# One-hot rows with gates: two operations over eight tokens in place of eight operations over one token

**Trace summary.** One profiled execution on the slowest core, in us unless ns is written; L12 is line 12 of the kernel. 1 busy time (PEld: TensorE's weight loads), 2 busy tenths in 40 slices (PEclk: granted clock), 3 DMA queues, 4 the chain that ended last, 5 costly groups with the idle time before them and its releaser, 6 DMA issues.

```text
span 3498.4 us, 41120 instructions
## 1 busy us (share of the span) xinstructions
PE 3240.8 (93%) x14740; PEld 2662.9 (76%) x14740; DVE 1955.3 (56%) x3719; ACT 1089.1 (31%) x1496; POOL 1966.4 (56%) x1568
## 2 busy tenths in 40 slices
PE   7999899999999998898999998888788799999997
PEld 6588787888888885687888887766676578888885
DVE  2511318991000015113179996776777589898888
ACT  2532223333222235122223333333333233233321
POOL 3044345565444467785775666776677555554553
PEclk9999899999999999898999999989889899999998
DMA  4022237777777740232299998999989999999995
GB/s 162 16 90 96 84 102 255 242 241 241 241 241 241 262 161 1 97 96 86 83 357 373 367 365 315 347 359 351 349 333 340 336 363 387 370 369 381 373 376 208
DMA packets 302663, 879.75 MB, mean 251 GB/s; under 512 B 44689, under 2 KB 77969, under 8 KB 299921
## 3 DMA queue, kind: packets, MB, share of 16 engines
q1 hardware_dynamic: 211216, 604.46, 49.4%
q0 software_dynamic: 91264, 272.96, 21.3%
HBM read 701.11 MB, written 176.16 MB: 251 GB/s over the span
## 4 chain that ended last, share of the span: by engine, by line
PE 67%; POOL 13%; DMA 7%; DVE 6%; issue 5%; DVEq 1%; ACT 1%; POOLq 0%; SPq 0%; ACTq 0%
PE ps L1142 22%; PE ps L1144 22%; PE ps L1143 22%; POOL value L723 7%; DMA v_row<-in_v_rows,row_i 6%; POOL v_row L759 5%; DVE acc L829 1%; DVE hot_row L1093 1%; PE ps L1320 1%; DVE hot_col L1091 1%; POOL w_lo L693 1%; POOL u_lo L693 1%; ACT probs L511 0%; DVE resid L788 0%; DMA g_in<-g_dram 0%
## 5 line engine op out<-in xcount | busy, mean ns | idle before, releaser
L1142 PE MATMUL ps<-xt_hi,w_hi 128*128 128x512 f32 (+1 forms) x2800 | 1145.3, 409 | 140.8 <-DVE hot_row L1093 110.0
L1143 PE MATMUL ps<-xt_lo,w_hi 128*128 128x512 f32 (+1 forms) x2800 | 1091.6, 390 | 0.0
L759 POOL DMA_INDIRECT v_row<-in_v_rows,row_i x512 | 692.0, 1352 | 564.7 <-DVE acc L829 471.6
L1144 PE MATMUL ps<-xt_hi,u_lo 128*128 128x512 f32 x2048 | 810.3, 396 | 0.0
L829 DVE SCALAR_TENSOR_TENSOR acc<-v_row,share,acc 128x1024 f32<-128x1024 f32 x512 | 658.1, 1285 | 217.6 <-DMA v_row<-in_v_rows,row_i 180.5
L1142 PEld LDWEIGHTS ps<-xt_hi,w_hi 128*128 128x128 f32 x2800 | 538.4, 192 | 235.3 <-issue 120.9
L723 POOL DMA_INDIRECT value<-act_dram,value_i x512 | 551.3, 1077 | 151.8 <-issue 146.4
L1143 PEld LDWEIGHTS ps<-xt_lo,w_hi 128*128 128x128 f32 x2800 | 538.7, 192 | 83.2 <-issue 0.5
L693 POOL TENSOR_TENSOR w_lo<-w_raw,w_hi 128x512 fp32r<-128x512 f32 x276 | 355.9, 1312 | 431.9 <-ACT w_hi L444 431.2
L693 POOL TENSOR_TENSOR u_lo<-u_raw,w_hi 128x512 fp32r<-128x512 f32 x256 | 362.3, 1437 | 341.8 <-ACT w_hi L595 331.8
L614 ACT ACTIVATE act_t<-ps 128x512 f32<-128x512 f32 x256 | 153.1, 598 | 1129.1 <-PE ps L1144 1129.1
(11 more groups left out here) (173 smaller groups left out, 3631.9 us busy)
## 6 DMA issues: line engine op xcount, KB each, us to landing
u_raw<-in_u_t SPq DMA_DIRECT2D x256, 512.0 KB, 6.3
w_raw<-in_weights SPq DMA_DIRECT2D x138, 512.0 KB, 3.4
lo_dram<-u_lo SPq DMA_DIRECT2D x128, 512.0 KB, 5.2
act_dram<-act_t SPq DMA_DIRECT2D x256, 256.0 KB, 5.1
u_lo<-lo_dram SPq DMA_DIRECT2D x128, 512.0 KB, 6.5
u_raw<-in_v_rows SPq DMA_DIRECT2D x128, 512.0 KB, 8.8
g_dram<-g_tile SPq DMA_DIRECT2D x16, 2048.0 KB, 11.8
act_in<-act_dram SPq DMA_DIRECT2D x128, 256.0 KB, 9.9
```

What stands on the lines that cost most here:

```text
L759: pool.indirect_dma_start(out=v_row[:, i % ROWS_DEEP, :], out_offset=None, in_=v_rows, in_offset=bass.IndirectOffsetOnAxis(ap=row_i[:, tt, ...
L1142: pe.matmul(where, lh, rh, start=first, stop=False)
L1143: pe.matmul(where, lh, rl, start=False, stop=False)
L1144: return pe.matmul(where, ll, rh, start=False, stop=last)
```

**Starting point.**

- time, median of 3: 3503.89 us (3503.04 to 3505.23)
- profiled execution: 3500.15 us, span 3498.4 us
- busy: TensorE / VectorE / GpSimd / ScalarE: 93% / 56% / 56% / 31% of the span
- TensorE's idle time before L1142, ended by `hot_row`: 110.0 us of 140.8
- spreading of gates, first and last `hot_row`: 2112.5 to 2729.6 us
- 2400 to 2600 us: TensorE / VectorE / GpSimd busy: 165.94 / 144.37 / 137.83 us
- 2400 to 2600 us: DMA share, granted clock: 0.92, 0.89

**Computes.**

```python
def chunk(xc):
    qh = (xc @ w_q).reshape(C, PEER_HEADS, 2, PEER_KEY_DIM).astype(f32)
    sc = jnp.einsum('chpd,hpnd->chpn', qh, keys.astype(f32))
    s1, i1 = lax.top_k(sc[:, :, 0], PEER_TOPK)
    s2, i2 = lax.top_k(sc[:, :, 1], PEER_TOPK)
    ...
    eidx = jnp.take_along_axis(cidx, fi, axis=-1)      # 128 experts for each token, of 128 x 128
    gate = jax.nn.softmax(fs, axis=-1)
    ue = u[eidx].astype(f32)
    act = jax.nn.gelu(jnp.einsum('cd,chkd->chk', xc.astype(f32), ue), approximate=False)
    ve = v[eidx].astype(f32)
    return jnp.einsum('chk,chkd->cd', gate * act, ve).astype(x.dtype)
```

**Patch.** The eight `tensor_scalar` (compare with the token's index, multiply by its gate) that make `hot_row` become one `tensor_tensor` (is_equal) over 8 tokens, which reads the indices and the numbers 0 to 127 by broadcast, and, behind a drain, a second `tensor_tensor` that multiplies `hot_row` in place by the gates, read by broadcast. The operation for `hot_col` stays and now stands between the two.

```diff
                 numbers = iota[:].unsqueeze(1).to_broadcast([P, BATCH, P])
-                dve.tensor_tensor(hot_col[:, j], all_t[:, 1, t0:t0 + BATCH].unsqueeze(2).to_broadcast([P, BATCH, P]), numbers, ALU.is_equal)
-                for b in range(BATCH):
-                    d = dve.tensor_scalar(hot_row[:, j, b, :], iota[:], all_t[:, 0, t0 + b:t0 + b + 1], all_t[:, 2, t0 + b:t0 + b + 1],
-                                          ALU.is_equal, ALU.mult)
-                d.then_inc(hot_made, 1)
+                first, second, gates = (all_t[:, c, t0:t0 + BATCH].unsqueeze(2).to_broadcast([P, BATCH, P]) for c in range(3))
+                dve.tensor_tensor(hot_row[:, j], first, numbers, ALU.is_equal)
+                dve.tensor_tensor(hot_col[:, j], second, numbers, ALU.is_equal)
+                dve.drain()
+                dve.tensor_tensor(hot_row[:, j], hot_row[:, j], gates, ALU.mult).then_inc(hot_made, 1)
```

**Predicted.** The prediction took the gates stage to be bound by the chain through gathered rows, not TensorE. 18 us from GpSimd plus 3 from VectorE, about 20 more less a little slack, gave 3520 us, 8 times in 10 between 3503 and 3546.

**Effect.** New time over old: 1.0058, so slower.

The changed kernel takes 3522.39 us (median of 9 runs, 3515.11 to 3530.39) against 3502.99 us (10 runs of the kernel before beside it): a ratio of 1.0058 with a 95% interval of 1.0047 to 1.0068, 19.4 us slower. The profiled execution took 3517.18 us (span 3515.4 us).

What follows compares the result with a forecast made beforehand.

Steps and rivals of the forecast that it cites:

- the chain of this stage runs through gathered rows: Where the gates are spread, v_row transfers and GpSimd's gather issues (28% and 19%) make the chain; hot_row and hot_col some 10%.
- a slower gather delays TensorE through VectorE's program order: In the gates stage VectorE's order ties each batch to three gathered rows; TensorE waits 110 us for hot_row.
- issues beside tensor_scalar are free and those beside two-tensor operations are held up: GpSimd's gather issues take 0.94 to 0.95 us beside tensor_scalar, 1.29 beside tensor_tensor, 1.92 beside the addition of rows.
- two more issues a batch grow by 0.3 us each, 38 us in all: On GpSimd, about two more gather issues per batch grow by some 0.3 us over 64 batches: 38 us.
- 47% of it, GpSimd's share of the chain, reaches the end, 18 us: Of the 38 us of longer gather issues, GpSimd's 47% of the gates stage's chain reaches the end: 18 us.
- VectorE's work grows by 0.1 us a batch or less, 3 to 6 us in all: On VectorE, hot_row goes from 2.41 to about 2.45 us a batch: 3 to 6 us more, partly on the path.
- the slack of the four row buffers: In the gathers' row buffers, slack was to take a little off the about 20 us of added time.
- The other side: In the gates stage transfers set the pace, issues are held no longer, three operations take 3.3 us: about 3491 us.

**Why the prediction came out right, and where its steps did not hold.**

The main cause: while VectorE reads two tensors of SBUF, GpSimd's issue of an indirect gather waits, and the change put two more such operations into each batch in place of eight beside which the issues ran free. With the numbers and the gates, the operands read by broadcast, taken from PSUM (where this kernel's matmuls write), and with the same three operations in the same order and 3.65 us of VectorE a batch in place of 3.66, the changed kernel took 3484.8 us in place of 3522.4. In the changed kernel's own trace 61 issues began beside the equality of hot_row or beside hot_col, before the last 0.03 us of either, and all were held up, by 59 us in all; with the operands in PSUM none was, of 127 beside the three operations. In that run the operand in PSUM is also named first, and the exchange was not tried by itself.

The six kernels show how that time reaches the end (holding: what the issues from 2120 to 2740 us take beyond 0.943 us each, which is what they take beside none of these operations; the first two rows are the changed kernel with operands moved to PSUM, the next two the kernel before with one edit):

| kernel | VectorE, us a batch | holding, us | time, us |
|---|---|---|---|
| changed, numbers and gates in PSUM | 3.65 | 47.5 | 3484.8 |
| changed, numbers in PSUM | 3.70 | 50.4 | 3486.3 |
| before, a ninth tensor_scalar | 3.54 | 56.2 | 3486.2 |
| before, hot_col's numbers in PSUM | 3.42 | 80.8 | 3499.2 |
| before | 3.44 | 82.6 | 3503.0 |
| changed | 3.66 | 114.5 | 3522.4 |

The time rises with the holding, by about (3522.4 - 3484.8) / (114.5 - 47.5) = 0.56 us for each us, and not with VectorE's time. The five kernels without the changed one give about 0.5 (a straight line through them).

Point by point:

- That the chain of this stage runs through gathered rows, and that a slower gather delays TensorE through VectorE's program order, came true. In the stretch from 2360 to 2392 us the transfers and the two issues have 33.5%, 21.4% and 17.0% of the chain after the change. TensorE's waits for hot_row grew from 110.0 to 123.4 us, and with numbers and gates in PSUM they fell to 97.2.
- That issues beside tensor_scalar are free and those beside two-tensor operations are held up, came true. In the kernel before 121 issues that began beside the tensor_scalar took 0.944 us in the mean; in the changed kernel 48 that began beside hot_col took 1.96. The Trainium skill, page "SBUF — State Buffer", section "Who interferes with whom", states that a VectorE instruction with two SBUF inputs contends with a GpSimd instruction that reads SBUF, since the second input comes through a read interface that both share. The trace agrees: with one operand in PSUM the same operations held none of 127 issues up.
- That two more issues a batch grow by 0.3 us each, 38 us in all, was near in its sum and wrong in its parts. The 0.3 us was misread. An issue of 1.29 us in the kernel before was taken for one beside hot_col, but it began at 2448.80 us, 0.40 us before hot_col did, beside the addition of a row just ahead of it:

```profile
2447.99 1.28 DVE L829 SCALAR_TENSOR_TENSOR acc<-v_row,share,acc 128x1024 f32<-128x1024 f32 x1 [1.55 <-DMA v_row<-in_v_rows,row_i]
```

An issue held by hot_col lost about 1 us (49.0 us for 48), but there was about one such issue a batch and not two (61 in 62 batches, counting those beside the equality). The operations of the batch cost 59 us more. Then 26 us came back beside the additions of rows, whose holding the prediction took as unchanged without a reason: net 32 us.

- That 47% of it, GpSimd's share of the chain, reaches the end, 18 us, was a fair guess and no more. The share is no measure of this: the shares of that stretch add up to 118%, since they count work that began before it, and the changed kernel, with more holding, has 38% there. By the 0.5 to 0.56 of the table the 32 us are worth 16 to 18 of the 19.4 us.
- That VectorE's work grows by 0.1 us a batch or less, 3 to 6 us in all, a part of it on the path, missed in its size. It grew by 0.22 us, 14 us in all, since hot_row's last product starts only when hot_col has ended (2449.08 us, 1.29 after hot_col's start, where two operations without a drain stand 1.13 apart) and ends after its own full 1.23 us. No run shows this time by itself on the path: with both operands in PSUM the batch took 3.65 us and the kernel 3484.8 us, and with one more tensor_scalar in each batch (3.54 us) the kernel before took 3486.2 us in place of 3503.8. In both the holding fell as well, so a cost of a few us is not excluded.
- The sum of these terms is 3504 + 18 + 3 = 3525 us, and 5 us were taken off for the slack of the four row buffers; no run shows that slack.
- The other side, in which transfers set the pace, the issues are not held up any longer, and the three operations run in 3.3 us (three times 1.13 is 3.39), 3491 us, did not come. A form without the holding beside the batch does lie there (3484.8 us), but with 3.65 us a batch.

So the direction came of the right mechanism. That the forecast of 3520 us lies within 3 us of the measured time is luck in good part: too small a hold on too many issues, and a return at the additions that was not foreseen, came out at 32 us in place of 38.

What stays open: why, where a batch ends a little later, fewer gathers are held beside the additions. The traces show that it is so (154 of 159 before, 96 of 166 with the ninth tensor_scalar); the shift of the gathers against the additions was not set by itself.

**What to carry to other kernels.**

Before fusing one-input operations of VectorE into two-tensor operations of the same length, look at GpSimd's timeline beside them: if it issues gathers on the path, an operand moved to PSUM can turn the loss into a gain (here 37.6 us between the changed kernel and the same with the numbers 0 to 127 and the gates copied once to PSUM; the copy of the numbers alone brought 36.1). Price it from the issues that begin beside each operation, not from the count of operations, and expect the meetings with all other two-tensor operations to shift too. A batch that got longer or shorter by 0.1 us tells little by itself in a stage that is bound by a chain of gathers.

**What the runs showed of the hardware that was not expected.**

An issue that is held up ends about 0.82 us after the end of the operation that held it, in all six kernels, and the next begins 0.30 us later: 1.12 us, close to the 1.13 us from the start of one of these operations to that of the next. So one held issue brings the next just behind the beginning of a further operation, where it is held for nearly all of it. In the changed kernel the issue at 2445.64 us waits for the addition that ends at 2446.73, and ends at 2447.55; the next, at 2447.85, falls 0.06 us behind the start of hot_col, and 48 issues did so.

A few hundredths of a us decide who waits, and the two sides wait very different times. With the numbers alone in PSUM, 58 issues came 0.02 to 0.04 us behind the start of the product, which still read two tensors of SBUF. They took their 0.93 to 0.95 us, and the product grew by 53 ns (1279 in the mean, 1226 in the changed kernel). With the gates in PSUM too, issues came as close behind it and it took 1225 ns.
